# 512-column products for more projections, row exchanges for rotations, squares in a later step, two head banks

**Profile.** How to read it: one execution, slowest core, us unless ns; L and a number is a source line. 1 busy time by engine, 2 the same in 40 slices (tenths; PEclk the granted TensorE clock), 3 DMA queues, 4 the chain that set the end, 5 groups by cost and what they waited for, 6 DMA issues and landing times.

```text
span 2869.3 us, 50364 instructions
## 1 busy us (share of the span) xinstructions
PE 2775.5 (97%) x18406; PEld 2504.2 (87%) x18406; DVE 1946.3 (68%) x2829; ACT 1382.3 (48%) x1931; POOL 505.5 (18%) x472
## 2 busy tenths in 40 slices
PE   8999999999999999989999999999999999999998
PEld 8998888888888899888888888899878889987887
DVE  4585568777754687668777754586767766676775
ACT  4434555544544447445554543453346454334553
POOL 0060034444411000022444421000000010000001
PEclk9999999999999999999999999999999999999999
DMA  6555445555555454444555555455444555444454
GB/s 226 165 165 184 138 141 181 186 185 185 183 191 184 145 172 156 132 147 147 190 187 184 185 190 184 152 165 162 159 148 150 167 184 169 162 155 153 147 170 139
DMA packets 131914, 481.71 MB, mean 168 GB/s; under 512 B 14768, under 2 KB 14896, under 8 KB 131632
## 3 DMA queue, kind: packets, MB, share of 16 engines
q1 hardware_dynamic: 130608, 475.06, 50.7%
q10 hardware_dynamic: 1152, 4.47, 0.4%
HBM read 477.38 MB, written 2.10 MB: 167 GB/s over the span
## 4 chain that ended last, share of the span: by engine, by line
PE 88%; DVE 6%; ACT 3%; POOL 2%; issue 1%; DMA 1%; ACTq 0%; DVEq 0%; POOLq 0%
PE BANK L458 32%; PE BANK L453 26%; PE BANK L459 16%; PE BANK L474 7%; DVE WLO L1296 2%; ACT WHI L882 1%; PE BANK L525 1%; PE BANK L830 1%; PE BANK L820 1%; PE BANK L465 1%; DMA TB<-tab 1%; PE BANK L679 0%; DVE TM L1885 0%; POOL M L2014 0%; DVE TM L1318 0%
## 5 line engine op out<-in xcount | busy, mean ns | idle before, releaser
L1296 DVE TENSOR_TENSOR WLO<-RING,WHI 128x1024 fp32r<-128x1024 f32 x902 | 1109.5, 1232 | 676.9 <-ACT WHI L882 670.7
L882 ACT ACTIVATE WHI<-RING 128x1024 fp32r<-128x1024 f32 x902 | 953.2, 1058 | 1152.3 <-PE BANK L459 641.1
L458 PE MATMUL BANK<-H,WHI 128*128 128x512 f32 x2560 | 918.7, 403 | 15.1 <-DVE H L1306 10.1
L453 PE MATMUL BANK<-H,WHI 128*128 128x256 f32 x4160 | 772.3, 288 | 22.8 <-DVE H L1306 19.5
L459 PE MATMUL BANK<-H,WLO 128*128 128x256 f32 x2560 | 720.4, 281 | 0.0
L453 PEld LDWEIGHTS BANK<-H,WHI 128*128 128x128 f32 x4160 | 656.8, 193 | 30.6 <-issue 23.8
L458 PEld LDWEIGHTS BANK<-H,WHI 128*128 128x128 f32 x2560 | 483.9, 189 | 136.9 <-issue 16.0
L453 PE MATMUL BANK<-H,WLO 128*128 128x256 f32 x2080 | 591.5, 284 | 0.0
L458 PE MATMUL BANK<-BIGR,WHI 128*128 128x512 f32 x1536 | 541.5, 398 | 3.5 <-DVE BIGR L1913 3.5
L459 PEld LDWEIGHTS BANK<-H,WLO 128*128 128x128 f32 x2560 | 486.2, 190 | 1.7 <-issue 1.0
L459 PE MATMUL BANK<-BIGR,WLO 128*128 128x256 f32 x1536 | 431.1, 281 | 0.0
(11 more groups left out here) (280 smaller groups left out, 2392.5 us busy)
## 6 DMA issues: line engine op xcount, KB each, us to landing
RING<-w SPq DMA_DIRECT2D x902, 512.0 KB, 3.3
X<-xT ACTq DMA_DIRECT2D x4, 512.0 KB, 10.0
TB<-tab ACTq DMA_DIRECT2D x1, 1536.5 KB, 16.7
outT<-M SPq DMA_DIRECT2D x3, 512.0 KB, 2.9
V<-vec ACTq DMA_DIRECT2D x1, 644.0 KB, 19.0
outT<-M SPq DMA_DIRECT2D x2, 256.0 KB, 3.2
BIG<-pos ACTq DMA_DIRECT2D x1, 128.0 KB, 3.9
V<-vec ACTq DMA_DIRECT2D x1, 8.0 KB, 6.9
```

The costliest lines, as they stand in the source:

```text
L453: last = mm(bank[:, 0:T], wt[s][:, kk, :], x, start=start and n == 0, stop=stop and n == 2)
L458: mm(bank[:, :], WHI[s][:, kk, :], both, start=start, stop=False)
L882: A(WHI[at % SPLIT][:, :, :], RING[at % RAW][:, :].rearrange("p (k n) -> p k n", k=UB), ACT.Copy)\
L1296: TT(WLO[at % SPLIT][:, :, :], RING[at % RAW][:, :].rearrange("p (k n) -> p k n", k=UB), WHI[at % SPLIT][:, :, :].bitcast(f32), ALU.subtra ...
```

**Timings so far.**

| what | before |
|---|---|
| median of 3 runs | 2869.17 us (2868.96 to 2871.13) |
| the profiled execution: its time, its span | 2871.13 us, 2869.3 us |
| mean granted clock of TensorE | 0.99 of full speed |
| TensorE matmul busy | 2775.5 us (97%), 18,406 instructions |
| VectorE, ScalarE, GpSimd busy | 1946.3 us (68%), 1382.3 us (48%), 505.5 us (18%) |
| chain that ended last, by engine | PE 88%, DVE 6%, ACT 3%, POOL 2%, issue 1%, DMA 1% |
| VectorE, reduction of a 512-column bank to 256 (L1301) | mean 690 ns |
| VectorE, a 256-column bank times the norm's scale (L1394) | mean 423 ns in the stretch 1915 to 2045 us |
| GpSimd, 256 columns times the norm's scale (L1967) | mean 914 ns |
| weight unit, 512 KB | 3.3 us from issue to landing, median |

**Computes.**

```python
def first_block(x, ...):
    for layer in range(2):
        h = rms_norm(x, mix_pre_g[layer])
        m = mixer_ab(h, ...) if layer % 2 == 0 else mixer_cd(h, ...)
        x = x + rms_norm(m, mix_post_g[layer])
        h = rms_norm(x, ffn_pre_g[layer])
        x = x + rms_norm(channel_mixer(h, ...), ffn_post_g[layer])
    return x

def mixer_cd(h, positions, ...):
    z = h @ w_in                  # latent q 512, latent kv 256, rope 64, recurrence 1024, gate 1024
    c_out = mla_attention(c_q, c_kv, k_rope, ...)
    d_out = rg_lru_branch(x_lru, y_gate, ...)
    return jnp.concatenate([c_out, d_out], axis=-1) @ w_out

def hybrid_layer(x, ...):
    p = split_columns(rms_norm_2(x, norm_g) @ w_in)
    # fox, diff, moba: softmax attention with 4 heads of 128; gla: gated linear attention
    q1, q2, k1, k2 = (partial_rope(t, *rope_diff) for t in (q1, q2, k1, k2))
    mq, mk = partial_rope(mq, *rope_moba), partial_rope(mk, *rope_moba)
    ...
    mixed = jnp.concatenate([fox, diff, moba, gla], axis=-1)   # each times silu(gate)
    return x + mixed @ w_out

def partial_rope(t, cos, sin):
    t1, t2, rest = t[..., :half], t[..., half:rot], t[..., rot:]
    return jnp.concatenate([t1 * cos - t2 * sin, t1 * sin + t2 * cos, rest], axis=-1)

def reference(x, ...):
    return second_block(first_block(x, ...), ...)
```

**Patch.** Five things are changed. The latent, recurrence and first hybrid projections become wide; in wide runs of kind "f" VectorE only adds the two halves of a bank, and GpSimd multiplies by the norm's scale and then frees the bank, where before VectorE did both. The rotations of the hybrid layers are made by exchanging rows with DMA copies and three VectorE operations over four heads at a time, in place of a TensorE product and three operations for each head. In the first norm GpSimd adds the squares and TensorE sums only twice; the tables are loaded in two parts, the second in the middle of that norm, and squares come one step later in every led run. The heads of three kinds alternate between banks 5 and 7. In the norms after a residual, VectorE splits the tile before while it waits for its own product. Some waits move with these.

```diff
@@ -147,8 +147,9 @@
-        RUN_X, RUN_C, RUN_Y = (Run(n, KT, "f", "H", "f", at) for n, at in ((8, CD_XL), (7, CD_CQ), (8, CD_YG)))
-        RUN_PROJ, RUN_VALUES = Run(29, KT, "f", "H", "f", Z_MISC), Run(16, KT, "q", "H", "q", Z_V)
+        RUN_X, RUN_C = (Run(n, KT, "f", "H", "f", at, wide=True) for n, at in ((8, CD_XL), (7, CD_CQ)))
+        RUN_Y = Run(8, KT, "f", "H", "f", CD_YG)
+        RUN_PROJ, RUN_VALUES = Run(29, KT, "f", "H", "f", Z_MISC, wide=True), Run(16, KT, "q", "H", "q", Z_V)
...
@@ -216,6 +217,7 @@
+                self.banks = 2 if kind in ("dsa", "mla", "fox") else 1
...
@@ -258,8 +260,8 @@
-        def head_bank(h):
-            return BANK[7][:, 0:T]
+        def head_bank(a, h):
+            return BANK[5 if a.banks == 2 and h % 2 else 7][:, 0:T]
...
@@ -299,9 +301,12 @@
-        ROPE_DIFF, ROPE_MOBA = [[(at + h, f"{kind}_rot", tcol(f"{kind}_cos", T), tcol(f"{kind}_sin", T))
-                                 for at in tiles for h in range(4)]
-                                for kind, tiles in (("diff", (Z_DQ, Z_DK)), ("moba", (Z_MQ, Z_MK)))]
+        TURNS = (("diff", Z_DQ), ("diff", Z_DK), ("moba", Z_MQ), ("moba", Z_MK))
+        TURN_ROWS = {"diff": [(0, 8, 8), (8, 0, 8), (64, 72, 8), (72, 64, 8)], "moba": [(0, 16, 16), (16, 0, 16)]}
+        SWAPPED = TM[:, 8:12, :]
+        def across(table):
+            return tcol(table, T).rearrange("p (a t) -> p a t", a=1).broadcast_to([P, 4, T])
...
@@ -509,9 +514,13 @@
-                    if h:
+                    if h and u0:
                         square_sums((2 * h - 2, 2 * h - 1))
-                square_sums((KT - 2, KT - 1))
+                if u0:
+                    square_sums((KT - 2, KT - 1))
+                else:
+                    pe.wait_ge(sem("ones"), 16)
+                    sums()
...
@@ -704,6 +712,7 @@
+                pe.wait_ge(sem("bank_free"), c["output"])
...
@@ -781,6 +790,7 @@
+                pe.wait_ge(sem("p_head_taken"), HEADS_1 + 12 * l + 4)
...
@@ -814,11 +824,12 @@
-                        if h0 + h >= 1:
-                            pe.wait_ge(sem("p_head_taken"), h0 + h)
+                        free = h0 + h + 1 - (a.banks if h else 1)
+                        if free:
+                            pe.wait_ge(sem("p_head_taken"), free)
                         p = turned_flat(h)
-                        mm(head_bank(h), a.value(0, h), p[:, 0:T], start=True, stop=False)
-                        mm(head_bank(h)[:, P:T], a.value(1, h), p[:, T:T + P], start=False, stop=True)\
+                        mm(head_bank(a, h), a.value(0, h), p[:, 0:T], start=True, stop=False)
+                        mm(head_bank(a, h)[:, P:T], a.value(1, h), p[:, T:T + P], start=False, stop=True)\
...
@@ -851,7 +862,6 @@
-                    later(48, rope(ROPE_DIFF)), later(59, rope(ROPE_MOBA)),
...
@@ -902,8 +912,8 @@
-                act.dma_start(TB[:, :], tab).then_inc(sem("tables"), 16)
-                act.dma_start(V[:, KT:], vec[:, KT:]).then_inc(sem("vectors"), 16)
+                    if quarter == 1:
+                        act.dma_start(TB[:, :TO["chunk"]], tab[:, :TO["chunk"]]).then_inc(sem("ones"), 16)
...
@@ -931,16 +943,18 @@
-                    for k in (2 * p, 2 * p + 1):
-                        square(k, X[:, k, :], "sq_read", e)
+                    for k in (2 * p - 2, 2 * p - 1) if p else ():
+                        square(k, X[:, k, :], taken, e)
+                    if u0 == 0 and p == 4:
+                        act.dma_start(TB[:, TO["chunk"]:], tab[:, TO["chunk"]:]).then_inc(sem("tables"), 16)
+                        act.dma_start(V[:, KT:], vec[:, KT:]).then_inc(sem("vectors"), 16)
                     if p >= 2:
                         high(u0 + SPLIT + p - 2, 0, 0)
                         tick(c)
+                for k in (KT - 2, KT - 1):
+                    square(k, X[:, k, :], taken, e)
                 high(u0 + SPLIT + 6, 0, 0)
                 tick(c)
-                if u0 == 0:
-                    act.wait_ge(sem("tables"), 16)
-                    act.wait_ge(sem("vectors"), 16)
...
@@ -967,7 +981,8 @@
-                    early = upo if r.kind in ("m", "add") or taps_led else upo - 1
+                    ends = r.tail and isinstance(i, int) and i * BANKS + j == r.n - 1
+                    early = upo if r.kind in ("m", "add") and not ends or taps_led else upo - 1
...
@@ -1041,10 +1059,12 @@
+                    if early and m == r.n - 1:
+                        leave(m, BANK[(o0 + m) % BANKS])
                     if m == r.last(m) and r.ends_unit(m):
                         high(u0 + SPLIT + ((m + 1) * r.blocks // UB - 1), 0, 0)
                         tick(c)
-                    if early:
+                    if early and m < r.n - 1:
...
@@ -1247,6 +1267,15 @@
+            def swap(l, n, o0):
+                kind, at = TURNS[n]
+                act.wait_ge(sem("bank_free"), o0 + at + 4)
+                if n or l:
+                    act.wait_ge(sem("roped"), len(MLA_ROPE) + 16 * l + 4 * n)
+                for src, dst, rows in TURN_ROWS[kind]:
+                    act.dma_start(SWAPPED[dst:dst + rows], BIG[src:src + rows, at:at + 4, :]).then_inc(sem("swapped"), 16)
+                yield
...
@@ -1262,6 +1291,7 @@
+                    *(later(at, swap(l, n, o0)) for n, at in enumerate((44, 53, 60, 68))),
...
@@ -1345,11 +1375,12 @@
-                            then(STT(TM[:, 8 + k % 2, :], M[:, k, :], vcol(post[0], KT * post[1] + k), TM[:, 10, :],
-                                     ALU.mult, ALU.mult))
-                            TT(X[:, k, :], X[:, k, :], TM[:, 8 + k % 2, :], ALU.add).then_inc(sem("x_new"), 1)
+                            STT(TM[:, 8 + k % 2, :], M[:, k, :], vcol(post[0], KT * post[1] + k), TM[:, 10, :],
+                                ALU.mult, ALU.mult).then_inc(sem("dve_step"), 1)
                             if k:
                                 halve(k - 1, pre, pl)
+                            dve.wait_ge(sem("dve_step"), step_no(c, "dve_step"))
+                            TT(X[:, k, :], X[:, k, :], TM[:, 8 + k % 2, :], ALU.add).then_inc(sem("x_new"), 1)
...
@@ -1390,8 +1421,9 @@
-                            then(both(at, bank))
-                        TT(at, at if r.wide else bank[:, 0:T], RS[:, :], ALU.mult).then_inc(sem("bank_free"), 1)
+                            both(at, bank).then_inc(sem("halves_added"), 1)
+                        else:
+                            TT(at, bank[:, 0:T], RS[:, :], ALU.mult).then_inc(sem("bank_free"), 1)
...
@@ -1689,6 +1724,18 @@
+            def turn(l, n):
+                kind, at = TURNS[n]
+                x = BIG[:, at:at + 4, :]
+                dve.wait_ge(sem("swapped"), 16 * step_no(c, "swapped", len(TURN_ROWS[kind])))
+                TT(SWAPPED, SWAPPED, across(f"{kind}_sin"), ALU.mult).then_inc(sem("turn"), 1)
+                yield
+                TT(x, x, across(f"{kind}_cos"), ALU.mult).then_inc(sem("turn"), 1)
+                yield
+                dve.wait_ge(sem("turn"), step_no(c, "turn", 2))
+                TT(x, x, SWAPPED, ALU.add).then_inc(sem("roped"), 4)
+                yield
...
@@ -1955,6 +2002,14 @@
+                if r.kind == "f" and r.wide:
+                    for m in range(r.n):
+                        pool.wait_ge(sem("halves_added"), step_no(c, "halves_added"))
+                        g.tensor_tensor(big(r.dst + m), big(r.dst + m), RS[:, :], ALU.mult).then_inc(sem("bank_free"), 1)
+                        if r is RUN_PROJ and m == 5:
+                            zeros()
+                    if r is RUN_PROJ:
+                        halves()
...
@@ -2025,13 +2080,16 @@
-            def hybrid(l):
-                pool.wait_ge(sem("decay_logit"), l + 1)
+            def zeros():
+                pool.wait_ge(sem("decay_logit"), step_no(c, "hybrids"))
                 g.memset(ST, 0.0)
                 g.memset(QQ, 0.0)
                 g.memset(KK, 0.0).then_inc(sem("gla_zeroed"), 1)
-                pool.wait_ge(sem("roped"), len(MLA_ROPE) + 16 * l + 8)
+            def halves():
+                pool.wait_ge(sem("roped"), len(MLA_ROPE) + 16 * (c["hybrids"] - 1) + 8)
...
@@ -2095,7 +2153,7 @@
-            cos[rows], sin[rows] = np.cos(ang).T, np.sin(ang).T
+            cos[rows], sin[rows] = np.cos(ang).T, (1 if half else -1) * np.sin(ang).T
...
```

More of the change, by code:

```diff
@@ L35 @@
 TAB = [("ident", 128), ("ones", 256), ("chunk", 256), ("causal", 256), ("diff_cos", 256), ("diff_sin", 256),
-       ("moba_cos", 256), ("moba_sin", 256), ("diff_rot", 128), ("moba_rot", 128), ("mla_rot", 128),
+       ("moba_cos", 256), ("moba_sin", 256), ("mla_rot", 128),
        ("freq", 1), ("pool_inv", 64), ("gla_mask", 192), ("head_row", 512)]
@@ L398, in program @@
         UP_OUTPUTS = first, first + second
-        SUMMED_ADDED = (1, 3, 5, 7, 9, 10)
+        SUMMED_ADDED = (0, 1, 3, 5, 7, 9, 10)
         FIRST_UNITS = ((0,), (1, 2), (3,)) + ((),) * 5
@@ L521, in square_sums @@
```

(21 more changed lines are left out.)

**Predicted.** The prediction took TensorE to bound the kernel, busy for 97% of the span. Its terms, 8 + 14 + 10 + 8 + 2 - 5 = 37 us saved, gave 2832 us, range 2812 to 2851.

**Effect.** Run time went down by 0.87%.

The changed kernel took 2843.23 us (median of 5 runs, 2836.43 to 2850.98), the kernel before in the same comparison 2869.07 us (5 runs, 2859.80 to 2871.13). The ratio is 0.9913, 95% interval 0.9888 to 0.9939: 26 us or 0.9% faster. The profiled execution took 2839.22 us, its span is 2837.4 us.

The account below looks back on a forecast made before the run.

Parts of the forecast that it names:

- the first norm: First norm: 14 of 16 products of squares go to GpSimd, 2.6 us table wait and slow start end; 10 us saved.
- The cost of freeing banks late: Banks freed by a 690 ns reduction and 914 ns GpSimd product, not one 423 ns operation; 5 us lost at run ends.
- The wide products: Latent, recurrence and hybrid projections: 1,168 block products at 0.353 us each instead of 0.360; about 8 us saved.
- The rotations: Two hybrid layers: 32 rotations leave TensorE and become row exchanges by DMA; 14 us saved.
- The head banks: Attention heads: of 16.8 us of waits for the one bank, 8 us credited, since some waits stay or move.
- earlier first half in the post norms: Each post norm: the earlier first half may give 2 us of the waits on L1306.
- The way to the slower side: Wide projections: without enough slack each of 73 outputs loses 1.18 us, 86 us, about 2918 us; slower by over 0.2%: 0.04.

**Why the prediction came out near, and which steps missed.**

The forecast was 2832 us, 2812 to 2851; 2843 us were measured, a gain of 26 us where 37 were summed. In the profiles 21 us of the gain lie outside the feed-forward networks, whose products the change leaves alone. The range held, but the sum was right for less than its parts say: the saved products are there, and waits and slower products behind waits took back more than the 5 us that were allowed for.

**The main cause of the gain is the first norm, 11.5 of the 26 us.** The forecast put 10 us on letting GpSimd add the squares and ending the wait for the whole table. With that part alone the kernel took 2859.7 us against 2871.3, and the first output's sums ended at 35.2 us instead of 46.2. This step was right in mechanism and size: 14 products of 0.43 us, a wait of 2.6 us, and the slow start behind that wait, where 24 records took 4.36 us instead of 2.87 and the mean granted clock was 0.60.

**The cost of freeing banks late was put at 5 us, and this step failed.** In the changed kernel VectorE adds the two halves of a wide output's bank, and GpSimd scales the result and frees the bank. The forecast said that inside a run three outputs of slack hide this longer way, and that only the ends of runs show it. Inside runs no weight product waited for a bank, so that half held. But at the ends of runs, and once at the decay products, which read the fifth output of a run that is still going, TensorE waited 15.9 us for the GpSimd product where the kernel before waited about 5 us. The term had the reduction and a GpSimd product of 914 ns. The product took 1284 ns in the mean, and the term lacked what stands in VectorE's queue ahead of the last reduction: at the second hybrid projection's end a row exchange's product of 1.22 us, then 0.68 us of reduction, then 1.64 us on GpSimd, and a wait of 3.1 us. GpSimd is only part of that. With VectorE scaling and freeing again the waits at those places were 13.3 us, since before the query projections TensorE waits 7.5 us for the low halves of the latent norm, on a VectorE that works almost without a gap. With the projections narrow again they were 5.7 us.

**The wide products were credited with 8 us, and net they gave nothing that can be measured.** A wide output spends one product of 512 columns and one of 256 on a weight block, a narrow one three of 256. The saving was sized from products that ran back to back, and it is there: in the hybrid layers TensorE was busy 972.8 us with wide products and 977.4 us with narrow ones. But the idle time was 37.6 us against 30.1 us. With these projections narrow again, and all else of the change kept, the kernel took 2838.4 us, no longer than the 2843.2 us of the changed one; wide, but with VectorE freeing the banks, it took 2836.8 us. The intervals of all three overlap.

**The rotations were credited with 14 us; their products are gone, but the hybrid layers shortened by 1.8 us only, 1012.1 to 1010.4.** TensorE's busy time in those layers fell by 14.2 us for rotations and wide products together, where 20 had been summed (14 and 58 of the 73 wide outputs' 8 us). Its idle time rose by 12.4 us: 5.0 at the value projections, 2.4 at the decay products and 4.8 at the linear-attention heads, less 1.7 at the one head bank, and about 2 elsewhere. The rest is the granted clock. Behind waits of 2.1 to 3.3 us in these layers the changed kernel has five stretches of 20 us with a mean granted clock of 0.83 to 0.91, the kernel before two. Two of the changed kernel's five, and then one of the kernel before:

```profile
2060.00:2080.00 20.00, 17.58 (x77) 14.48 (x76) 10.13 (x11) 5.54 (x7) 0.00 (x0) 0.91 0.33 113
2180.00:2200.00 20.00, 16.82 (x85) 14.52 (x84) 17.47 (x25) 13.55 (x20) 2.78 (x3) 0.83 0.33 106
```

```profile
2215.00:2235.00 20.00, 16.07 (x84) 13.65 (x83) 19.14 (x31) 12.42 (x20) 0.00 (x0) 0.91 0.37 118
```

Summed over windows of 2 us, what the granted clock lacks to full speed comes to 15.3 us in the hybrid layers of the changed kernel, 6.8 us in the kernel before and 10.2 us with the projections narrow again. With that taken off the busy time, an estimate, TensorE's work at full clock fell by 22.7 us, and by 13.1 us with narrow projections, which is the rotations' part. So the products were saved about as summed, and 12.4 us of idle time and 8.5 us of slower clock used them up. The forecast had a term for the slow clock in the first norm only. No run put the rotations' products back alone.

**The head banks were credited with 8 us; the wait fell by 8.7 and 4.8 came back elsewhere.** With two banks the waits of the sparse and latent attention heads, 3.6 and 3.4 us, went and nothing came back. In the hybrid layers the wait fell from 9.8 to 8.1 us, and the linear-attention heads, which share bank 5 with the fox heads, now wait for their copies, 2.4 us in each layer. With fox back on one bank that wait went and 5.4 us of waits for the bank came back: for fox the second bank moves a wait. The **earlier first half in the post norms** was put at 2 us; the waits for normed tiles fell by 0.9 us.

**The way to the slower side**, a loss at each of 73 outputs, did not occur: the product that frees a bank is waited for four times in the whole trace.

**What no step had** is that the compared profiles differ by 10 us in the first feed-forward network, which the change leaves alone. In the profiles of the two kernels and five variants each network took either about 551 or about 560 us, at the same granted clock. Without the two networks the changed kernel's profile gains 21 us. With stretches of slower clock that come and go it widens the intervals to 0.5%, and the smaller differences between variants, 5 to 7 us, are not settled. What chooses the rate was not found.

**What to carry to other kernels.**

Price a faster product on the busiest engine together with the way its result is freed: inside a run slack hides that way, but each place where other work waits for one certain output, such as the next stage for the last, pays all of it, with whatever stands ahead in the freeing engine's queue. Count too what runs at a lower clock behind such a wait. When a shared bank or engine takes a wait away, look for the next user of it, who may now wait instead. And where a stage that was not touched moves by as much as the effect that is looked for, compare stages, not totals.

**What the runs showed of the hardware that was not expected.**

TensorE has two issue rates that the granted clock does not tell apart: a product of 512 and one of 256 columns start 0.346 us or 0.353 us after the pair before, 2% apart, and a feed-forward network of 551 or 560 us keeps one of the two for most of its length.

A short wait can cost more than its length, since products behind it may run at 1.2 GHz. Before the linear-attention heads of the changed kernel TensorE idled 2.42 us, and the granted clock then was 0.50 for 2.7 us at least, where a float32 product of 256 columns, two records, took 1.06 us instead of 0.60; with fox on one bank, without that wait, it stayed at 1.00 at the same place. The windows of the changed kernel ahead of the wait and behind it, and then that of the other kernel:

```profile
2064.00:2068.00 4.00, 3.84 (x17) 2.82 (x16) 1.78 (x3) 2.28 (x4) 0.00 (x0) 1.00 0.42 138
2070.30:2073.00 2.70, 2.70 (x9) 2.34 (x10) 0.99 (x1) 0.00 (x0) 0.00 (x0) 0.50 0.61 202
```

```profile
2069.00:2071.70 2.70, 2.70 (x18) 2.49 (x17) 2.70 (x4) 1.06 (x1) 0.00 (x0) 1.00 0.20 71
```

The same GpSimd product takes either about 0.74 us or 1.6 to 1.8 us: of 105 in the changed kernel 46 took less than 0.76 us and 59 more than 1.6 us. The timeline of GpSimd and VectorE in the gates of the first hybrid layer shows what goes with it, and it is which of the two starts first. The long one starts 0.16 us after VectorE's subtraction of two SBUF tensors and ends 0.60 us behind it, as if it had waited for its end. The short one starts 0.38 us ahead of the next subtraction, and then the subtraction is the longer one, 1.44 us instead of 1.22. So it is in the hybrid layers throughout: the long ones there started while VectorE worked on two SBUF tensors, the short ones ahead of it.

```profile
2141.11 1.66 POOL L2008 TENSOR_TENSOR BIG<-BIG,RS 128x256 f32<-128x256 f32 x1 [7.00 <-DVE BIG L1331]
2145.63 0.73 POOL L2008 TENSOR_TENSOR BIG<-BIG,RS 128x256 f32<-128x256 f32 x1 [2.86 <-DVE BIG L1331]
...
2140.95 1.22 DVE L1326 TENSOR_TENSOR WLO<-RING,WHI 128x1024 fp32r<-128x1024 f32 x1
...
2146.01 1.44 DVE L1326 TENSOR_TENSOR WLO<-RING,WHI 128x1024 fp32r<-128x1024 f32 x1 [0.46 <-ACT WHI L892]
```

The Trainium skill, page "GPSIMD Engine Reference", section "Specifications", says that GpSimd shares its SBUF interfaces with VectorE and contends with VectorE instructions that have two SBUF inputs. The trace agrees: 1.66 us for the product that started beside one and 0.73 us for the one that started ahead of one. Here it hits the last output of a run, whose product stands in TensorE's way: it starts at 2510.20 us, 0.15 us after a subtraction, and takes 1.64 us of the 3.1 us wait. At 0.74 us the wait would be about 0.9 us shorter, an estimate.
